# The first 32 own tokens run ahead through mixer, routing and expert gathers

## The edit

The first 32 of a core's own tokens lie among tokens 0 to 255, so they attend to two key tiles only and every causal key is among their 256 chosen. They now take their own way through attention, gates, up and output projection, norms, query and routing, in pieces placed between the key and value projections, with products whose four groups of 32 columns of the array each hold a quarter of the output. The up, output and query weights are loaded once more for the other tokens, and `keysT` as well. The adaLN row sums that the early way needs are moved forward from behind the attention loop.

The routing of the early tokens has 4 heads x 32 tokens on the partitions. Its 32 tiles of picks (2 rounds x 16) are gathered as half rows of 1024 f32: 32 gathers of in-vectors and 32 of out-vectors, 0.5 MB each. The first 16 dot products stand ahead of the attention loop, two stand in each of its rounds; the products with the out-vectors (`early_y`) stand between the steps after the loop.

The last phase then gathers 96 rows a pick, and its first gather waits until all `early_y` products are done. The attention loop leaves out the early tokens' columns in stick-breaking attention. Cut to its core:

```diff
+QUART = D // 4
+EKEYS = 2 * P
+EROUND = PH // 4
+ETILES = EROUND * PK
...
+DOTS_AHEAD = 16
+EARLY_Y_AT = (7, 14, 20, 26, 32)
+EARLY_END = (56, 60, 64, 68)
...
 IDLE_PRODUCTS = 2
-DVE_PIECES = 6
+DVE_PIECES = 8
 ADA_PE = 2
...
+    rows = [kv(u * 2 * D, 2 * D) for u in range(3)] + [hr(u * 2 * D, 2 * D) for u in range(4)] + [
+        ring[1 + u // 2][:, u % 2 * 2 * D:(u % 2 + 1) * 2 * D] for u in range(4)]
+    early_rows = [ring[1 + u // 4][:, u % 4 * D:(u % 4 + 1) * D] for u in range(8)] + [hr(u * D, D) for u in range(3)]
+    last_chunk = kv(8 * D, CHUNK)
...
+    def early_buffer(t):
+
+        if t < DOTS_AHEAD:
+            return t % 4
+        if t < ETILES + 8:
+            return (t + 4) % 8
+        return ((4, 5, 6, 7, 0, 1, 2, 3, 8, 9, 10))[(t - ETILES) % 11]
...
     def nq(n):
 
-        first = STEP * (NT - 1 - n)
+        first = max(STEP * (NT - 1 - n), EARLY)
         return OWN - first, first
+
...
+                sp.wait_ge(sem("gate_done"), n)
+                load(f"gate{n}", I["w_gate"][n])
+            sp.wait_ge(sem("ada_summed"), DVE_PIECES)
+            load("early_up0", I["w_up"][0])
+            sp.wait_ge(sem("gate_done"), 4)
+            load("early_up1", I["w_up"][1])
+            sp.wait_ge(*early_dve("logits"))
+            for c in range(4):
+                sp.dma_start(e_x[c * EARLY:(c + 1) * EARLY, :], I["x_own"][0:EARLY, c * QUART:(c + 1) * QUART]).then_inc(
+                    sem("early_side_in"), 16)
+            sp.wait_ge(*early_pe("up_sb"))
+            load("early_out0", I["w_out"][0])
+            sp.wait_ge(*early_pe("up_sa"))
+            load("early_out1", I["w_out"][1])
+            sp.wait_ge(*early_pe("out_first"))
+            load("early_q0", I["w_query"][0])
+            sp.wait_ge(*early_pe("out"))
+            load("early_q1", I["w_query"][1])
+            sp.wait_ge(*early_dve("h2"))
+            sp.dma_start(pair_room[:], I["keysT"]).then_inc(sem("early_side_in"), 16)
+            sp.wait_ge(*early_pe("q0"))
...
+            load("up0", I["w_up"][0])
+            load("up1", I["w_up"][1])
+            sp.wait_ge(*early_pe("s1"))
+            sp.dma_start(x_own, I["x_own"]).then_inc(sem("x_own_in"), 16)
...
+            def early_up(n):
+
+                slot_wait(pe, f"early_up{n}")
+                w = weights(f"early_up{n}", 4)
+                for k in range(4):
+                    for c in range(4):
+                        last = pe.matmul(in_group(2, c, n * QUART, QUART), e_oT[:, (4 * n + k) * EARLY:(4 * n + k + 1) * EARLY],
+                                         w[:, k, c * QUART:(c + 1) * QUART], start=(n == 0 and k == 0), stop=(k == 3), skip_group_check=True)
+                last.then_inc(sem("early_pe"), 1)
+
...
+            def early_route_scores(pair):
+
+                pe.wait_ge(sem("early_side_in"), 16 * 6)
+                for r in range(2):
+                    for c in range(4):
+                        last = pe.matmul(in_group(2 + pair, c, r * P, P), e_qT[:, r * P + c * EARLY:r * P + (c + 1) * EARLY],
+                                         e_keysT[:, 2 * (4 * pair + c) + r, :], start=(r == 0), stop=True, skip_group_check=True)
+                last.then_inc(sem("early_pe"), 1)
...
+            early_scores()
+            pe.wait_ge(sem("ksb_read"), 3)
+            early_logits()
+            sb_value_tile(0)
+            early_sums()
+            pe.wait_ge(sem("gate_kept"), 2)
+            sb_value_tile(1)
+            early_turn()
+            own("gate2", 2, "gate_done")
+            early_values()
...
+            sb_keys(4)
+            own("gate3", 0, "gate_done")
+            sum_parts(2, 6)
+            sum_parts(0, 4)
+            pe.wait_ge(*early_dve("part2"))
+            sum_parts(3, 6)
+            pe.wait_ge(*early_dve("part0"))
+            sum_parts(1, 4)
+            early_gates()
+            pe.wait_ge(sem("gate_kept"), 3)
+            early_up(0)
+            early_up(1)
+            pe.wait_ge(sem("gate_kept"), 4)
+            pe.wait_ge(sem("ksb_read"), 5)
+            early_parts()
+            sb_keys(5, 0, KC // 2)
+            pe.wait_ge(*early_act("gates"))
...
+            pe.wait_ge(*early_act("mergedT"))
+            early_out(0)
+            early_out(1)
+            sb_keys(6, 0, KC // 2)
+            pe.wait_ge(*early_act("y_squared"))
+            early_norm_sum(0, 0).then_inc(sem("early_pe"), 1)
...
+            early_query(0)
+            sb_value_tile(2, 0, KC // 2)
...
+            sb_value_tile(3, KC // 2)
+            pe.wait_ge(*early_act("q1"))
+            early_turn_two(1, e_q)
+            pe.wait_ge(sem("ksb_read"), 7)
+            sb_value_tile(4, 0, KC // 2)
+            pe.wait_ge(*early_act("qT1"))
+            early_route_scores(1)
+            sb_value_tile(4, KC // 2)
+            pe.wait_ge(sem("ksb_read"), 8)
...
+            sb_value_tile(7)
...
+            def early_y(first, end):
+
+                for t in range(first, end):
+                    early_row_wait(pe, ETILES + t)
+                    for c in range(4):
+                        last = pe.matmul(in_group(3, c, 0, QUART), e_weights[:, t, :],
+                                         early_rows[early_buffer(ETILES + t)][:, c * QUART:(c + 1) * QUART],
+                                         start=(t == 0), stop=(t == ETILES - 1), skip_group_check=True)
+                    last.then_inc(sem("early_y_done"), 1)
+
...
-            pe.wait_ge(sem("gate_kept"), 3)
+            pe.wait_ge(*early_act("s0"))
             sa_logits(0)
             for n in range(NT):
                 sb_sums(n, 0)
                 sb_sums(n, 1)
                 if n:
                     sa_turn(n)
-                else:
-                    own(C_LAST_GATE, 3, "gate_done", 0, KC // 2)
...
             scores(0)
+            for half in range(2):
+                last = pe.matmul(ps[0:OWN - EARLY, half, :], ident[:, EARLY:OWN], in_halves(h2)[half], start=True, stop=True)
+            last.then_inc(sem("h2T_done"), 1)
+            early_y(EARLY_Y_AT[1], EARLY_Y_AT[2])
             last_queries()
+            early_y(EARLY_Y_AT[2], EARLY_Y_AT[3])
             for c in range(1, SCORES_FIRST):
                 scores(c)
+            early_y(EARLY_Y_AT[3], EARLY_Y_AT[4])
+            pe.wait_ge(sem("h2T_ready"), 3)
...
-                    last = pe.matmul(bank(half), diag[j % DIAGS], rows[j % ROWBUFS][:, D + half * HALF:D + (half + 1) * HALF],
+                    last = pe.matmul(bank(half), diag[j % DIAGS][0:OWN - EARLY, :],
+                                     rows[j % ROWBUFS][0:OWN - EARLY, D + half * HALF:D + (half + 1) * HALF],
                                      start=(j == 0), stop=(j == NPICK - 1))
                     if j == NPICK - 1:
...
-                act.activation(gelus[:, j:j + 1], dots[:, j:j + 1], ACT.Gelu).then_inc(sem("gelu_done"), 1)
+                act.activation(gelus[0:OWN - EARLY, j:j + 1], dots[0:OWN - EARLY, j:j + 1], ACT.Gelu).then_inc(sem("gelu_done"), 1)
...
+            best(9)
+            early_mask_scores()
+            early_smallest()
+            best(1)
+            early_m()
+            early_scale_prob()
+            best(5)
+            dve.wait_ge(*early_pe("turned"))
+            dve.tensor_copy(e_probT, bank(6)).then_inc(sem("early_dve"), 1)
+            best(7)
...
+            best(3)
+            dve.wait_ge(*early_act("y_squared"))
+            dve.tensor_tensor(e_scaled, ps[:, 2, 0:QUART], e_parts(0), ALU.mult).then_inc(sem("early_dve"), 1)
...
+            best(TOPK // 8 - 26)
...
+            def early_route(n):
+
+                dve.wait_ge(*early_act(f"s{n}"))
+                best16(2, lambda r: e_s[:, n, r, :], lambda r: r_work[:, r, :], lambda r: val[:, 0, r, :], lambda r: idx_v[:, 0, r, :],
+                       range(5))
+                best_rest(best_pairs(PK))
+                less_best(n)
+                pick_pairs(0, PK, PK)
+                picks = slice(n * PK, (n + 1) * PK)
+                order(dve.scalar_tensor_tensor(e12[:, 0], e12[:, 0], float(NK), e12[:, 1], ALU.mult, ALU.add))
+                order(dve.tensor_scalar(eid[:, NPICK - ETILES:NPICK][:, picks], e12[:, 0], 2.0, 1.0, ALU.mult, ALU.add))
+                dve.tensor_scalar(eid[:, NPICK - 2 * ETILES:NPICK - ETILES][:, picks], e12[:, 0], 2.0, None, ALU.mult).then_inc(
+                    sem("early_dve"), 1)
+                pick_shares(n)
+                order(dve.tensor_tensor(e_gates[:, picks], ex[:, 0, :], tot[:, 1, 0, :].broadcast_to([P, PK]), ALU.mult))
...
+            def early_dots(first, end):
+
+                dve.wait_ge(*early_act("h2_all"))
+                for t in range(first, end):
+                    early_row_wait(dve, t)
+                    row = early_rows[early_buffer(t)]
+                    dve.tensor_tensor_reduce(row, row, h2_all, 1.0, 0.0, ALU.mult, ALU.add, e_dots[:, t:t + 1]).then_inc(
+                        sem("early_dot_done"), 1)
+
+            early_route(0)
```

(81 more changed lines are left out.)

925 lines of the change are left out of this document (618 added, 307 removed).

## The program it belongs to

```python
k_sel = min(TOPK_MAX, T // 4)                      # 256 causal keys per query
h = rmsnorm(x, g_pre_mix) * (1 + scale1) + shift1
y = token_mixer(h, positions, w_in, w_up_sb, w_up_sa, w_out)
x = x + gate1 * rmsnorm(y, g_post_mix)
h = rmsnorm(x, g_pre_ffn) * (1 + scale2) + shift2
y = peer_ffn(h, w_query, sub_keys, expert_in, expert_out)
x = x + gate2 * rmsnorm(y, g_post_ffn)

# peer_ffn: 8 heads, 128 x 128 product keys, 16384 experts, D = 1024
q = (xt @ w_query).reshape(n_tok, 8, 2, 128)
s = einsum('nhpd,hpkd->nhpk', q, sub_keys)
sv, si = top_k(s, 16)
cand = sv[:, :, 0, :, None] + sv[:, :, 1, None, :]
top_s, top_p = top_k(cand, 16)                     # eid: the chosen experts
g = softmax(top_s)
a = einsum('cd,chkd->chk', x, expert_in[eid])
y = einsum('chk,chkd->cd', g * gelu(a), expert_out[eid])
```

## Baseline

| what | value |
|---|---|
| time, median of 3 runs | 783.89 us (783.62 to 810.71) |
| time of the profiled execution | 784.62 us |
| its span, slowest core (core 7) | 782.8 us |
| granted TensorE clock, mean of core 7 | 0.962 |
| PE busy | 625.7 us (80%) |
| DVE busy | 477.3 us (61%) |
| ACT busy | 198.2 us (25%) |
| POOL busy | 226.7 us (29%) |
| DMA | 206.09 MB, mean 263 GB/s |

### Its profile

The page is one execution under the profiler, slowest core; times in us unless marked ns, Lnnn a source line. Parts: engine busy times, 40 slices in busy tenths (PEclk is TensorE's granted clock), DMA queues, the critical chain, the costliest instruction groups (busy, mean ns, idle before and its releaser), DMA issues.

```text
span 782.8 us, 6493 instructions; the slowest of 8 cores (778.5 to 782.8 us)
## 1 busy us (share of the span) xinstructions
PE 625.7 (80%) x2168; PEld 317.3 (41%) x2168; DVE 477.3 (61%) x1017; ACT 198.2 (25%) x441; POOL 226.7 (29%) x207
## 2 busy tenths in 40 slices
PE   3799998999999999999776696775965749648665
PEld 3745654444444476547532332423322213213222
DVE  6616766999960355225774855847658476494444
ACT  1327514413244377412120200202002020020002
POOL 0100000533584012001625253242442524415400
PEclk9999999999999999999989999999898988979998
DMA  8999474136942410297999999999999999999993
GB/s 266 332 338 331 165 268 158 54 108 227 331 166 82 153 64 1 65 311 244 302 340 344 344 342 329 333 332 343 346 341 323 345 341 345 322 343 343 345 344 116
DMA packets 28691, 206.09 MB, mean 263 GB/s; under 512 B 3697, under 2 KB 3697, under 8 KB 7153
## 3 DMA queue, kind: packets, MB, share of 16 engines
q0 software_dynamic: 21312, 153.63, 57.7%
q1 hardware_dynamic: 7344, 52.04, 19.7%
q10 hardware_dynamic: 2, 0.02, 0.0%
HBM read 205.14 MB, written 0.52 MB: 263 GB/s over the span
## 4 chain that ended last, share of the span: by engine, by line
PE 48%; DMA 30%; DVE 12%; issue 4%; ACT 3%; POOL 1%; SPq 0%; DVEq 0%; ACTq 0%; POOLq 0%
DMA kv_room<-in_experts,eid 13%; PE ps L726 11%; DMA h_room<-in_experts,eid 11%; PE ps L420 7%; PE ps L530 7%; PE ps L391 6%; PE ps L444 3%; DMA ada_room<-in_experts,eid 3%; DMA ring<-in_w_ada_cols 3%; PE ps L626 2%; PE ps L649 2%; PE ps L538 1%; PE ps L508 1%; PE ps L541 1%; PE ps L356 1%
## 5 line engine op out<-in xcount | busy, mean ns | idle before, releaser
L726 PE MATMUL ps<-kv_room,h_room 128*128 128x512 f32 x232 | 115.4, 632 | 45.4 <-DVE h_room L1338 45.3
L726 PE MATMUL ps<-h_room 128*128 128x512 f32 x192 | 101.6, 670 | 55.5 <-DVE h_room L1338 55.5
L1347 DVE CUSTOM_DVE_ANT_0 kv_room<-kv_room,later 128x1024 f32<-128x1024 f32 x58 | 71.0, 1224 | 59.2 <-DMA kv_room<-in_experts,eid 59.0
L977 ACT ACTIVATE h_room<-h_room 128x1 f32<-128x1 f32 x128 | 26.0, 203 | 303.4 <-DVE h_room L1347 303.4
L1418 POOL DMA_INDIRECT h_room<-in_experts,eid x48 | 56.2, 1172 | 148.3 <-PE ps L726 98.1
L1418 POOL DMA_INDIRECT kv_room<-in_experts,eid x58 | 68.9, 1188 | 86.6 <-PE ps L726 82.5
L1347 DVE CUSTOM_DVE_ANT_0 h_room<-h_room,later 128x1024 f32<-128x1024 f32 x48 | 58.8, 1226 | 52.0 <-DMA h_room<-in_experts,eid 51.8
L726 PEld LDWEIGHTS ps<-kv_room,h_room 128*128 128x128 f32 x232 | 43.4, 199 | 115.3 <-DVE h_room L1338 72.9
L726 PEld LDWEIGHTS ps<-h_room 128*128 128x128 f32 x192 | 38.1, 211 | 115.3 <-DVE h_room L1338 78.5
L1382 POOL TENSOR_TENSOR ada_row<-ada_row,ada_room 128x512 f32<-128x512 f32 x40 | 52.3, 1308 | 56.4 <-ACT ada_room L838 53.9
L420 PE MATMUL ps<-h_room,ring 128*128 128x512 f32 x128 | 55.4, 593 | 0.8 <-ACT kv_room L808 0.8
(11 more groups left out here) (220 smaller groups left out, 843.5 us busy)
## 6 DMA issues: line engine op xcount, KB each, us to landing
ada_room<-in_w_ada_rest POOLq DMA_DIRECT2D x16, 1024.0 KB, 5.6
ring<-in_w_gate SPq DMA_DIRECT2D x4, 2048.0 KB, 9.9
ring<-in_w_ada_cols SPq DMA_DIRECT2D x3, 2048.0 KB, 17.3
ring<-in_w_query SPq DMA_DIRECT2D x3, 2048.0 KB, 11.6
h_room<-in_xT SPq DMA_DIRECT2D x16, 256.0 KB, 16.0
ring<-in_w_up SPq DMA_DIRECT2D x2, 2048.0 KB, 12.8
ring<-in_w_out SPq DMA_DIRECT2D x2, 2048.0 KB, 8.0
ring<-in_w_qix SPq DMA_DIRECT2D x2, 1024.0 KB, 25.1
```

The source lines that it names most:

```text
L726: last = pe.matmul(bank(half), diag[j % DIAGS], rows[j % ROWBUFS][:, D + half * HALF:D + (half + 1) * HALF], start=(j == 0), stop=(j == NP ...
L977: act.activation(gelus[:, j:j + 1], dots[:, j:j + 1], ACT.Gelu).then_inc(sem("gelu_done"), 1)
L1347: dve.tensor_tensor_reduce(in_row, in_row, h2, 1.0, 0.0, ALU.mult, ALU.add, dots[:, j:j + 1]).then_inc(sem("dot_done"), 1)
```

## Measured

New time over old: 1.2398, so slower.

The changed kernel takes 976.18 us (median of 10 runs, 965.15 to 987.62) against 784.39 us before. Some executions of either kernel run in a slower state of the chip; the ratio of the others is 1.2398, with a 95% interval of 1.2344 to 1.2451. It is slower by 24%. The profiled execution took 963.46 us, a little less than each of the ten, and its slowest core (core 5) has a span of 961.7 us.

What follows compares the result with a forecast made beforehand. The prediction took gathers to bound the last phase and TensorE the part before the attention loop. 784 - 100 + 38 + 10 + 30 = 762 us, less some 7 us, gave 755 us, range 722 to 792 us.

Steps and rivals of the forecast that it cites:

- 78 us, less 7 given back: Ahead of the last phase: 38 us before the attention loop, 10 in it, 30 after it; some 7 us given back.
- 96 rows at the rate of 128 rows: Last phase: gathers stay at 336 GB/s, so 128 picks take 299 us instead of about 399, removing 100 us.
- the front: Ahead of the attention loop: 20 us of early products and as much in waits; loop starts about 38 us later.
- a gain of 7 us: Stick-breaking columns left out and adaLN sums moved forward were to give back some 7 us.
- The loop itself: Attention loop: 10 us longer by its two dots a round.
- From its end to the first gather of the last phase: After the loop: 26 MB of early gathers and weight loads, 77 us against 46; main gathers wait for last early product; 30 us.
- The strongest way to the other side: Early chain stalls TensorE, VectorE's line starts the loop 75 us late, loop and tail longer: about 802 us.

## Review

### Why the prediction was wrong

**The main cause.** The forecast was 755 us, 29 us faster; measured was 976 us, 192 us slower. Two things made it so, each by itself enough to put the time above the forecast's 792 us. The last phase, which was to shrink by 100 us because its gathers carry a quarter fewer bytes, grew by 13 us on the mean of the cores and by 24 us on the slowest: gathers of 96 rows to partitions 0 to 95 are no cheaper than gathers of 128. And the part ahead of it grew by 151 us (the first gather of the last phase is issued at 518.4 us instead of 367.5, mean of the cores of one execution of either kernel), where 78 us, less 7 given back, had been allowed. So the miss is 113 us in the last phase and 80 us ahead of it. Of the slowdown itself, most lies ahead of the last phase: 101 us ahead of the attention loop, 50 us between the loop's start and the first gather.

**Step that failed: "96 rows at the rate of 128 rows".** The forecast took 336 GB/s as a property of the queues and divided the bytes by it: 2.34 us a pick. But the rate depends on the set of partitions that a gather writes. In the changed kernel the queues ran at 233 to 253 GB/s, by core, and were always busy. With gathers of 96 rows in the kernel before (from the twelfth pick on), it took 823.6 us instead of 785.8. With 64 rows to partitions 0 to 63 it took 722.2 us, at 206 GB/s with full queues; with the same 64 rows to partitions 32 to 95 it took 688.2 us, at 233 GB/s with the queues 74% busy, and VectorE, not the queues, set the pace. And with the gathers of the changed kernel put back to 128 rows, a third more bytes, it took 942.6 us, 1.1994 times the kernel before instead of 1.2398. Written to partitions 0 to 63 alone, an 8 KB row takes 647 ns; it takes 309 ns where both sides of partition 64 get equally many. 96 rows from partition 0 put 64 rows on one side and 32 on the other.

The Trainium skill has this in its page "SBUF — State Buffer", section "Door 1: The DMA port swizzle": bit 6 of the partition number picks one of two groups of eight ports, so partitions 0 to 63 reach 8 of 16. This case's traces agree for 64 rows: 206 GB/s with full queues for 0 to 63, and 309 ns rows again for 32 to 95.

**What stays open in it.** The imbalance alone does not explain how slow the 96 rows are. By it they should cost what their fuller side costs, that is what 64 rows on partitions 0 to 63 cost. Those brought the last phase from 413.3 to 351.4 us over 117 picks, 0.53 us less a pick, which gives an estimate of 2.6 us instead of 3.1. Measured were 3.2 us a pick in the changed kernel and 3.3 us with 96 rows in the kernel before. In the traces all rows of the 96-row gathers are slow (512 ns for the quickest hundredth, 578 ns in the middle), not only two thirds of them. The Trainium skill's page "DMA: Bandwidth & Descriptors", section "Why a DMA increments its semaphore by 16 and not by 1", says that a transfer over 96 partitions is dealt to all 16 engines. Which rows each engine then gets, and whether engines meet at a port by that, is a guess that no run tried; nor did any run gather 96 rows evenly on both sides of partition 64, so whether the forecast's 2.34 us can be had that way is not shown.

**Step that was mis-sized: the front.** The forecast had 38 us ahead of the attention loop: 20 us of added products and as much in waits. The loop started 101 us later on average and 106 us on the slowest core, where TensorE was busy 55 us longer and idle 51 us longer. About 29 us of the busy time are the early tokens' products, half again the estimate. The early query products, a third of them, show that four groups of columns do run side by side (64 products in 3.6 us at full clock, or 57 ns each, where a full-width product of twice the columns takes 446 ns), and that a wait costs twice: the second half, right after TensorE had waited for weights, took 6.4 us. Another 16 us are adaLN sums and a gate projection moved ahead, which the forecast counted as part of a gain of 7 us and not as a cost here, and some 10 us are old products that took longer, half of that the index scores at a lower granted clock. The idle time, more than twice what was forecast, is in places that it had not looked at one by one: the index scores (18.6 us instead of 2.0, behind adaLN pieces on ScalarE and VectorE), the adaLN rows (8.3 us), the output and query weights (7.4 us) and the start of the loop (19.0 us, for VectorE's routing and dot products). Ahead of the loop VectorE itself waited 11.7 us for the rows of the early gathers, which the forecast, with its 1.22 us a dot, left at nothing. With the early output and query loads cut to almost nothing the loop started 6 us earlier. With the sixteen dot products and their gathers left out it started 15.6 us earlier on the six cores at full clock. With two of ScalarE's adaLN pieces moved away it started 3.8 us earlier, hardly clear of the 2 us by which this start differs between executions. So the loop's late start has no single cause; it is the sum of added work, of a lower clock and of four waits. That sum is read from the traces; the experiments took away only parts of it.

**Steps that held, roughly.** The loop itself took 74.1 us instead of 65.2, 9 us more, where 10 us was forecast for two dot products a round. From its end to the first gather of the last phase it took 83.8 us instead of 44.0, 40 us more, where 30 us was forecast: from 440 to 500 us the queues ran at 324 to 342 GB/s with the early out-vectors and weights, as the forecast had it. (It took the first gather before to be at 370.6 us; that is a later one, the first is at 368.2.) From 500 to 523 us the queues are no longer full (75% busy), and what holds the first 96-row gather there is the other half of this step, that it waits for the last product with the early out-vectors (`early_y`), which stands behind the routing's products on TensorE. Its indices are ready 21 us earlier:

```profile
L1687 DVE SCALAR_TENSOR_TENSOR eid<-q_room x3: 148/150/154, 502.1 to 502.5; 32x1 uint32<-32x1 f32 x3
...
L2034 POOL DMA_INDIRECT kv_room<-in_experts,eid x3: 906/909/921, 523.1 to 525.4; - x3
```

This is what uses the tile `eid` between 500 and 530 us (line, engine, count; shortest, median and longest ns; first and last start): the index of the best row is written at 502.1 us, and the gather that reads it starts at 523.1 us. The strongest way to the other side that the forecast named, 802 us, had the loop start 75 us late, behind waits of the early chain and VectorE's routing and dots. That is three quarters of the 101 us measured, and those waits are among its causes; but it kept the 100 us that the gathers were to save, and so was still 174 us short.

### What to carry to other kernels

A rate read from full-width gathers does not carry over to gathers of fewer partitions: ask which partitions are left out. If rows are to be saved, try to leave them out evenly on both sides of partition 64: the last phase with the same 64 rows a pick took 351 us on partitions 0 to 63 and 312 us on 32 to 95 (for 96 rows no run tried it). A chain of waits that names a transfer for 15 us gives no price for it; the idle time of the engine that needed it does (here 3.9 us), together with the lower clock that it may have afterwards. And work put into "free" slots of an engine that is busy throughout has to be priced with the waits of every in-order engine it passes, one by one.

### What the runs showed of the hardware

- Gathers of 96 rows to partitions 0 to 95 were on average slower per gather than those of 128 rows, 3.2 to 3.3 against 3.1 us, and on no core quicker, with the queues full in both cases (busy shares of 1.02 and 0.99).
- 8 KB rows take 309 ns in the middle of all runs that write both sides of partition 64 equally, and 647 ns, within 4% for nearly all, when only partitions 0 to 63 are written.
- The 96-row gathers also make the cores unequal: last phases of 416 to 439 us in the changed kernel and 417 to 454 us in the kernel before with 96 rows, against 413 to 417 us and 412 to 415 us with 128 rows.
- A wait of TensorE can cost more than its length. The same index scores took 966 ns each instead of 608 when they had waits of 8 us between them, at a granted clock of 0.70 in that stretch against 1.00 before.
